# The weighted sum of two expert rows and its norms, written as a stage of its own

**Profile.** The page is one execution under the profiler, slowest core; times in us unless marked ns, Lnnn a source line. Parts: engine busy times, 40 slices in busy tenths (PEclk is TensorE's granted clock), DMA queues, the critical chain, the costliest instruction groups (busy, mean ns, idle before and its releaser), DMA issues. The chain is left out here.

```text
span 3669.4 us, 42539 instructions
## 1 busy us (share of the span) xinstructions
PE 3244.2 (88%) x16281; PEld 1613.8 (44%) x16281; DVE 1311.3 (36%) x2942; ACT 663.8 (18%) x1378; POOL 357.6 (10%) x438
## 2 busy tenths in 40 slices
PE   8988699949957899739999999898699999999998
PEld 5454344424544444324444444565434443444344
DVE  6442211133243111154999941264412122212222
ACT  1142122221321122120010021253101010101011
POOL 0122111130001111111000000023100000000000
PEclk9989799969978999859999999999799999999999
DMA  7861899732012999625334443782489999999995
GB/s 264 242 224 58 299 356 335 279 101 65 1 57 76 342 351 348 212 76 184 103 113 136 104 166 111 271 306 89 176 332 415 417 405 406 410 417 406 405 413 205
DMA packets 282783, 887.72 MB, mean 242 GB/s; under 512 B 35712, under 2 KB 75488, under 8 KB 233520
## 3 DMA queue, kind: packets, MB, share of 16 engines
q1 hardware_dynamic: 254160, 807.56, 58.5%
q0 software_dynamic: 28288, 77.91, 5.9%
q10 hardware_dynamic: 224, 0.79, 0.1%
HBM read 805.15 MB, written 80.99 MB: 241 GB/s over the span
## 5 line engine op out<-in xcount | busy, mean ns | idle before, releaser
L2841 PE MATMUL ec_gu<-ec_ring,ec_xg 128*64 128x512 f32 x2048 | 454.6, 595 | 0.9 <-ACT ec_xg L2993 0.9
L245 PE MATMUL proj_ps<-xT,proj_w 128*128 128x512 f32 x992 | 430.9, 596 | 0.0
L245 PE MATMUL proj_ps<-proj_w,xT 128*128 128x512 f32 (+2 forms) x896 | 360.1, 564 | 18.9 <-DMA proj_w<-in_w_in 18.9
L245 PEld LDWEIGHTS proj_ps<-xT,proj_w 128*128 128x128 f32 x992 | 189.3, 191 | 237.7 <-issue 237.4
L2841 PEld LDWEIGHTS ec_gu<-ec_ring,ec_xg 128*64 128x64 f32 x2048 | 142.1, 137 | 303.3 <-issue 303.3
L245 PEld LDWEIGHTS proj_ps<-proj_w,xT 128*128 128x128 f32 x896 | 172.1, 193 | 205.0 <-issue 155.9
L2870 PE MATMUL ec_yp<-ec_ring,ec_hT 128*64 128x512 f32 x1024 | 248.7, 636 | 0.0
L1151 PE MATMUL moe_gu_ps<-moe_w,moe_xg 128*64 128x512 f32 x1024 | 226.8, 595 | 17.7 <-ACT moe_xg L1266 17.7
L696 PE MATMUL mix_o<-mix_w,xT 128*128 128x512 f32 x384 | 174.5, 615 | 21.9 <-DMA mix_w<-in_w_out 21.9
L274 ACT ACTIVATE proj_o<-proj_ps 128x512 f32<-128x512 f32 (+1 forms) x120 | 70.8, 590 | 611.8 <-PE proj_ps L245 611.8
L2019 DVE SCALAR_TENSOR_TENSOR band_big<-proj_hit,proj_row,band_big 128x516 f32<-128x516 f32 x256 | 173.5, 750 | 2.4
(11 more groups left out here) (518 smaller groups left out, 3722.7 us busy)
## 6 DMA issues: line engine op xcount, KB each, us to landing
ec_ring<-in_w_gate SPq DMA_DIRECT2D x128, 1024.0 KB, 9.7
ec_ring<-in_w_up SPq DMA_DIRECT2D x128, 1024.0 KB, 11.9
ec_ring<-in_w_down SPq DMA_DIRECT2D x128, 1024.0 KB, 12.3
moe_w<-in_exp_w_gate SPq DMA_DIRECT2D x32, 2048.0 KB
moe_w<-in_exp_w_up SPq DMA_DIRECT2D x32, 2048.0 KB
moe_w<-in_exp_w_down SPq DMA_DIRECT2D x32, 2048.0 KB, 10.4
proj_w<-in_w_in SPq DMA_DIRECT2D x22, 2048.0 KB, 10.9
proj_w<-in_w_ada SPq DMA_DIRECT2D x16, 1536.0 KB
```

What stands on the lines that cost most here:

```text
L245: mm = nc.tensor.matmul(bank[0:jb["op"], 0:jb["ow"]], lhs, rhs, start=(k == 0), stop=(k == nk - 1))
L2841: mm = nc.tensor.matmul(gu_ps[n][half, :], xg[:, k, c0:c0 + CAP], w[:, m * D_FF + n * 512:m * D_FF + (n + 1) * 512], start=(k == 0), stop= ...
```

**Timings so far.**

- median of 3 runs: 3671.94 us (3667.67 to 3672.35)
- the profiled execution: 3671.13 us, span 3669.4 us
- TensorE busy: 88% of the span
- VectorE busy: 36%
- ScalarE busy: 18%
- GpSimd busy: 10%
- first and last instruction of `exp0` on the compute engines: 751.14 us, 793.90 us
- the first compute instruction of the next stage: 794.76 us
- last `xT` copy of `exp1` ends: 1617.40 us
- first compute instruction of the stage behind it: 1618.50 us

**Computes.**

```python
# first block, layers i = 0, 1 (D = 1024, 512 tokens)
x = layer_norm(ALPHA * x + moe(x, ...), ln_g[i, 1], ln_b[i, 1])
# second block, directly behind layer 1
h = rmsnorm(x, g_norm_mix) * (1.0 + sc1) + sh1
... = h @ w_in                     # h is used nowhere else
```

**Change tried.** A new function, `expert_sum`, takes the place of `closing(..., moe=...)`. Gain and shift of the norm that feeds `xT` come in as rows of 128 and are turned by TensorE to columns; they are applied by ScalarE as scale and bias of the copy from the turned banks to `xT`, in eight copies of 128 columns for each tile where two of 512 stood. VectorE goes on to the sum of the next tile before it finishes the tile before. In `exp1` the first norm's gain and shift are applied by VectorE in two combined operations, and the mean square of the second norm is taken by ScalarE. In `exp0` the rows of `x` leave the stage without gain and shift; these are applied to the rows by GpSimd in the scan. Blank lines and the declarations of the small tiles and semaphores are left out below.

```diff
+def expert_sum(nc, name, x, xT, ident, sbr, y, gain, shift, second=None, h=None):
+    posA, posB, wA, wB, _ = sbr
+    vecs = [gain, shift] if second is None else [second["gain"], second["shift"], second["one_plus"]]
+    src = x if second is None else h
+    with stage(nc, name) as st:
+        rows = [[st.sb(f"row{n}{t}", [P, D]) for t in range(NT)] for n in range(2)]
+        idx = [st.sb(f"idx{n}", [P, NT], U32) for n in range(2)]
+        g, b = (st.sb("g", [P, D]), st.sb("b", [P, D])) if second else (None, None)
+        crow, ccol, eps = st.sb("crow", [len(vecs) * KD, P]), st.sb("ccol", [P, len(vecs) * KD]), st.sb("eps", [P, 1])
...
+        with nc.Block() as block:
+            @block.sync
+            def _(sp):
+                for n, v in enumerate(vecs):
+                    sp.dma_start(crow[n * KD:(n + 1) * KD, :], v.rearrange("(k p) -> k p", p=P)).then_inc(vec_in, 16)
+                if second:
+                    sp.dma_start(g[:], bcast_rows(gain)).then_inc(gb_in, 16)
+                    sp.dma_start(b[:], bcast_rows(shift)).then_inc(gb_in, 16)
+            @block.gpsimd
+            def _(pool):
+                pool.wait_ge(idx_ready, 1)
+                for t in range(NT):
+                    for n in range(2):
+                        pool.indirect_dma_start(out=rows[n][t][:], out_offset=None, in_=y,
+                                                in_offset=bass.IndirectOffsetOnAxis(ap=idx[n][:, t:t + 1], axis=0)) \
+                            .then_inc(got[t], 16)
+            @block.tensor
+            def _(pe):
+                n_c = len(vecs) * KD
+                pe.wait_ge(vec_in, 16 * len(vecs))
+                nc.tensor.transpose(c_ps[:, 0:n_c], crow[:], ident[0:n_c, 0:n_c]).then_inc(c_turned, 1)
+                for n in range(2 * NT):
+                    t, r = n // 2, n % 2
+                    if r == 0:
+                        pe.wait_ge(hat_ready, t + 1)
+                    if n >= 4:
+                        pe.wait_ge(t_done, n - 3)
+                    for c in range(4):
+                        f = (4 * r + c) * P
+                        mm = nc.tensor.transpose(t_ps[n % 4][:, c * P:(c + 1) * P], src[:, t, f:f + P], ident[:])
+                    mm.then_inc(t_ready, 1)
+            @block.vector
+            def _(dve):
+                V = nc.vector
+                def total(t):
+                    dve.wait_ge(got[t], 32)
+                    dve.wait_ge(scaled, t + 1)
+                    V.scalar_tensor_tensor(rows[0][t][:], rows[1][t][:], wB[:, t:t + 1], rows[0][t][:], ALU.mult, ALU.add)
+                    V.drain()
+                    V.scalar_tensor_tensor(x[:, t, :], x[:, t, :], ALPHA, rows[0][t][:], ALU.mult, ALU.add)
+                    V.drain()
+                    for q in range(2):
+                        V.bn_stats(stats[:, t, q, :], x[:, t, q * 512:(q + 1) * 512])
+                    V.drain()
+                    V.bn_aggr(mv[:, t, :], stats[:, t, :, :].rearrange("p a b -> p (a b)"))
+                    V.drain()
+                    V.tensor_scalar(sq[:, t:t + 1], mv[:, t, 1:2], LN_EPS, None, ALU.add).then_inc(var_ready, 1)
+                def first(t):
+                    m, r = mv[:, t, 0:1], rstd[:, t:t + 1]
+                    dve.wait_ge(sq_done, t + 1)
+                    V.reciprocal(r, sq[:, t:t + 1])
+                    if second is None:
+                        V.drain()
+                        V.scalar_tensor_tensor(nmr[:, t:t + 1], m, -1.0, r, ALU.mult, ALU.mult).then_inc(rs_ready, 1)
+                        return
+                    if t == 0:
+                        dve.wait_ge(gb_in, 32)
+                    V.scalar_tensor_tensor(x[:, t, :], x[:, t, :], m, g[:], ALU.subtract, ALU.mult)
+                    V.drain()
+                    V.scalar_tensor_tensor(x[:, t, :], x[:, t, :], r, b[:], ALU.mult, ALU.add).then_inc(y_ready, 1)
+                def again(t):
+                    dve.wait_ge(sq2_done, t + 1)
+                    V.reciprocal(rstd2[:, t:t + 1], sq2[:, t:t + 1]).then_inc(rs2_ready, 1)
+                V.tensor_copy(idx[0][:], posA[:])
+                V.tensor_copy(idx[1][:], posB[:])
+                V.drain().then_inc(idx_ready, 1)
+                V.memset(eps[:], EPS2)
+                dve.wait_ge(c_turned, 1)
+                V.tensor_copy(ccol[:], c_ps[:, 0:len(vecs) * KD])
+                V.drain()
+                if second:
+                    V.scalar_tensor_tensor(ccol[:, 0:KD], ccol[:, 2 * KD:3 * KD], 1.0, ccol[:, 0:KD], ALU.add, ALU.mult)
+                    V.drain()
+                V.drain().then_inc(cols_ready, 1)
+                for t in range(NT + 1):
+                    if t < NT:
+                        total(t)
+                    if t >= 1:
+                        first(t - 1)
+                    if second and t >= 2:
+                        again(t - 2)
+                if second:
+                    again(NT - 1)
+            @block.scalar
+            def _(act):
+                def weigh(t):
+                    act.wait_ge(got[t], 32)
+                    nc.scalar.activation(rows[0][t][:], rows[0][t][:], ACT.Copy, scale=wA[:, t:t + 1]).then_inc(scaled, 1)
+                def root(t):
+                    act.wait_ge(var_ready, t + 1)
+                    nc.scalar.activation(sq[:, t:t + 1], sq[:, t:t + 1], ACT.Sqrt).then_inc(sq_done, 1)
+                def hat(t):
+                    act.wait_ge(rs_ready, t + 1)
+                    nc.scalar.activation(x[:, t, :], x[:, t, :], ACT.Identity, bias=nmr[:, t:t + 1], scale=rstd[:, t:t + 1]) \
+                        .then_inc(hat_ready, 1)
+                def square(t):
+                    act.wait_ge(y_ready, t + 1)
+                    nc.scalar.activation(h[:, t, :], x[:, t, :], ACT.Square, scale=D ** -0.5, accum_out=ms[:, t:t + 1])
+                    nc.scalar.drain()
+                    nc.scalar.activation(sq2[:, t:t + 1], ms[:, t:t + 1], ACT.Sqrt, bias=eps[:, 0:1]).then_inc(sq2_done, 1)
+                def hat2(t):
+                    act.wait_ge(rs2_ready, t + 1)
+                    nc.scalar.activation(h[:, t, :], x[:, t, :], ACT.Copy, scale=rstd2[:, t:t + 1]).then_inc(hat_ready, 1)
+                def columns(t):
+                    for r in range(2):
+                        n = 2 * t + r
+                        act.wait_ge(t_ready, n + 1)
+                        for c in range(4):
+                            k = 4 * r + c
+                            e = nc.scalar.activation(xT[:, k, t * P:(t + 1) * P], t_ps[n % 4][:, c * P:(c + 1) * P], ACT.Identity,
+                                                     bias=ccol[:, KD + k:KD + k + 1], scale=ccol[:, k:k + 1])
+                        e.then_inc(t_done, 1)
+                act.wait_ge(cols_ready, 1)
+                weigh(0)
+                for t in range(NT + 3):
+                    if t + 1 < NT:
+                        weigh(t + 1)
+                    if t < NT:
+                        root(t)
+                    if second is None:
+                        if 1 <= t <= NT:
+                            hat(t - 1)
+                        if 2 <= t <= NT + 1:
+                            columns(t - 2)
+                    else:
+                        if 1 <= t <= NT:
+                            square(t - 1)
+                        if 2 <= t <= NT + 1:
+                            hat2(t - 2)
+                        if t >= 3:
+                            columns(t - 3)
 def ln(gain, shift):
     return dict(kind="ln", eps=LN_EPS, gain=gain, shift=shift, one_plus=None)
 
@@ -1344,8 +1517,7 @@
             moe_experts(nc, f"moe{i}", x, ident, sbr, idx, oneh, slots, weights, y_dram, w, w_ready)
             nc.clear_and_free_semaphores(w_ready[0] + w_ready[1])
             nc.all_engine_barrier()
-    closing(nc, f"exp{i}", x, xT, ident, norms, alpha=ALPHA, h=h,
-            moe=dict(posA=sbr[0], posB=sbr[1], wA=sbr[2], wB=sbr[3], y=y_dram))
+    expert_sum(nc, f"exp{i}", x, xT, ident, sbr, y_dram, norms[0]["gain"], norms[0]["shift"], norms[1] if len(norms) > 1 else None, h)
 
 
 def memory_pairs(memq, mk, mv, xT):
@@ -1677,7 +1849,7 @@
                 zs_half(1)
 
 
-def mlstm_scan(nc, q, k, v, a_tok, e_tok, negm, sel, mask, hs):
+def mlstm_scan(nc, a, x, q, k, v, a_tok, e_tok, negm, sel, mask, hs):
 
     NH = ML_HEADS
     combos = [(d, h) for d in range(2) for h in range(NH)]
@@ -1688,6 +1860,7 @@
         diag = [st.sb(f"diag{r}", [P, NT, P]) for r in range(2)]
         dec = [st.sb(f"dec{r}", [P, S]) for r in range(3)]
         wt = [st.sb(f"wt{r}", [P, S]) for r in range(2)]
+        gain, shift, gs_in = st.sb("gain", [P, D]), st.sb("shift", [P, D]), st.sem("gs_in")
         rd = st.sb("rd", [P, 2, NT])
         rd2 = st.sb("rd2", [P, 2, NT])
         s_ps, b_ps = [st.ps(f"s{r}") for r in range(2)], [st.ps(f"b{r}") for r in range(2)]
@@ -1697,6 +1870,21 @@
```

(27 more changed lines are left out.)

**Predicted.** Both expert sums, alone between barriers with TensorE almost idle, were taken to count in full. Gains of 17 us (second) and 4 us (first), less 2 us in the scan, made 19 us: 3653 us, range 3643 to 3664.

**Effect.** The edit saved 0.69% of the run time.

The kernel now takes 3645.45 us (median of four runs, 3644.73 to 3646.63) against 3670.35 us (3667.67 to 3672.35) for the kernel before: 24.9 us less, a ratio of 0.9931 with a 95% interval from 0.9916 to 0.9945. The forecast was 3653 us, with a range from 3643 to 3664.

The account below looks back on a forecast made before the run.

Parts of the forecast that it names:

- Forecast for the second stage: Second expert sum: first sum near 1556, about 44 us to the last copy, stage end near 1600, 17 us less.
- The terms by engine: Second expert sum, per tile: VectorE 4.5 us for sum and statistics, about 2.8 us for two norm passes; ScalarE's copies 2.6 us.
- What the forecast named first as waste: Second expert sum before: VectorE runs one tile's two norms to their end before the next sum; no separate size given.
- Forecast for the first stage: First expert sum: 33.1 us from first sum to last copy becomes 29 to 30; in all 4 to 5 us less.
- Forecast of narrow copies at 0.32 us: Second expert sum, ScalarE: eight narrow copies at 0.32 us from start to start make 2.6 us a tile.
- The rival that put them at 0.6 us: Narrow copies cost 0.6 us, 16 us in all; with the scan holds, near 3684 us; chance of slower 0.03.
- Forecast of 2 us paid back in the scan: Scan: eight GpSimd passes of some 2.4 to 3.4 us come back, most should hide; 2 us allowed as loss.
- The rival in which each pass holds VectorE by 2.1 us in the scan: Scan: eight GpSimd passes cost 17 us in all; with the slower copies, near 3684 us; chance of slower 0.03.
- The sum: Whole kernel: 17 + 4 - 2 = 19 us less, 3653 us; chance of faster 0.91.

**Why the prediction held, and where its parts were off.**

**The main cause.** The kernel is 24.9 us faster chiefly because its second expert sum became 17.8 us shorter, 54.87 us in place of 72.65. Of these, 13.2 us lie between the first sum and the last copy (56.35 us before, 43.14 us after). The largest cause that a run shows there is that GpSimd's passes over the rows left the stage. Before, its passes over the first two tiles held VectorE's sums of the third and fourth: 3.36 us and 3.21 us for passes that take 1.28 and 1.22 us alone, twice over, 8.1 us in all. Cutting only GpSimd's passes to one column, in the kernel before with its order, statistics and loads, shortened the stretch from 56.35 to 47.38 us, 9.0 us; the four held passes and 0.8 us on two VectorE operations beside the third tile's passes account for all of it.

What share of the 13.2 us this is depends on the side from which it is taken. Putting two GpSimd passes for each of three tiles into the changed kernel lengthened its stretch by 4.3 us only, to 47.45 us. So with such passes in place the rest of the change, by itself, brought the stretch from 56.35 to 47.45 us, 8.9 us. Each part alone brings about 9 us and both together 13.2, not 18: in the changed order some GpSimd passes fall beside VectorE's statistics, which they don't hold, or while ScalarE's copies end the stage anyway, as a pass of 3.23 us did that ended 0.6 us before ScalarE took up its tile.

The Trainium skill says on the page "SBUF — State Buffer", section "Who interferes with whom", that a VectorE instruction with two SBUF inputs contends with a GpSimd instruction that reads SBUF, and that one with at most one such input does not outside the two-port modes. In the section "SBUF: two separate sides" of that page the Trainium skill says that whichever of the two starts first holds the shared ports for the whole instruction, and the other blocks. The runs agree: 3.21 us for two inputs in SBUF, ending 1.1 us after the GpSimd pass that began first, 1.29 us for the statistic beside a pass as alone, and 0.56 us for a product that reads PSUM, beside a pass as without.

**The rest of the second stage.** 4.5 us come ahead of the first sum: 2.7 us because the first row is weighed 9.44 us after the stage begins in place of 12.15, and 1.8 us because the first sum no longer waits for the fold of a spread vector. No run takes the spread loads out alone; in the traces the first row was weighed 11.4 us after the first gather began with five such loads beside it and 8.7 us with two. Once the passes are gone, the other 4.2 us of the stretch come from the order of the tiles and the squares on ScalarE together; the changed kernel with both undone took 47.71 us, 4.6 us more. They can't be split into two prices: the order alone undone cost 1.3 us, the squares alone 4.7 us, both 4.6 us.

**Forecast for the second stage: first sum near 1556, stretch 44 us, 17 us less.** It was 17.8 us less, with a stretch of 43.14 us. The first sum came 10.7 us after the stage's first instruction where it had been 15.2, which on the scale of the kernel before is 1556.5; the rows were sooner by 2.7 us, not by the 4 forecast. The terms by engine were near: VectorE's step of 7.05 us against the 7.3 us forecast, and the copies of all four tiles left to ScalarE at the end, 11.5 us against 10.4. Four steps and four tiles' copies at the forecast prices make 39.6 us; the 4.4 us up to 44 were not spelled out. Measured, VectorE was done after 28.6 us and ScalarE 14.5 us later, 3 us of which were not copies but the last square and norms. What the forecast named first as waste, that VectorE brings one tile to its end before the next, is worth little by itself once GpSimd's passes are gone: in the changed kernel with one tile after the other the step grew by 2.8 us and the stage by 1.3 us only, since the copies that had piled up on ScalarE then ran in VectorE's shadow. With the second sum alone put back the kernel took 3665.0 us, only 4.5 us less than the kernel before beside it (3669.5 us, interval 0 to 8 us): by the total time, too, the large share is this stage's.

**Forecast for the first stage: 4 to 5 us less.** It was 4.75 us: 1.0 us because the rows were in sooner, 3.7 us in the stretch from first sum to last copy, which took 29.41 us where 29 to 30 were forecast. No run splits the 3.7 us; in the trace before, GpSimd's passes held three VectorE operations in this stage by 5.7 us in all, and after the change no such pass is left in it.

**Forecast of narrow copies at 0.32 us.** They took 0.36 us, 2.88 us for eight against 2.6 us; a miss of 0.3 us a tile that the total can't show. The rival that put them at 0.6 us falls.

**Forecast of 2 us paid back in the scan: the step that failed.** The scan paid nothing. GpSimd's eight passes took 18.7 us in it, at 2.32 us each, and the VectorE products beside them kept their times; one input of each lies in PSUM, and the one kind of operation that was held, of four columns, has both in SBUF. From VectorE's 384-column product, early in the scan, to the first VectorE instruction of the next stage it took 71.12 us before and 71.10 us after, so the term that was put at 2 us measured nothing. The reason given for most of it to hide, that these products read PSUM, fits; the allowance for the rest was the error. The scan as a whole was 1.4 us shorter, by its first products (below), which no step foresaw. The rival in which each pass holds VectorE by 2.1 us in the scan falls.

**The sum.** 17.8, 4.75 and 1.4 us make 23.9 us of the measured 24.9, where 17, 4 and -2, 19 us, were forecast. Of the 5.9 us between forecast and measurement 3.4 us are the scan's, 0.8 us the second stage's and 0.75 us the first's; the last 1.0 us lies in stages that the change doesn't touch, where runs of one kernel differ by more. So the kernel ended at 3645.45 us, inside the range and near its fast end: all three stages gained more than forecast, and the 1.4 us of the scan were luck.

**What to carry to other kernels.**

Before an engine is given work because it is idle, look at what its operands share with its neighbours: GpSimd passes over SBUF that looked free took VectorE's passes with two SBUF inputs from 1.22 to 1.28 us up to 3.21 to 3.36 us, and cost nothing beside products that read PSUM. The same passes can be moved to a stage where VectorE works out of PSUM. Gains found by taking parts out one at a time need not add up: here two of 9 us made 13.2. And where two engines take turns, shortening the step of one moves the queue to the other: price the last engine's backlog at the end of the stage, not only the step.

**What the runs showed of the hardware that was not expected.**

The scan's first products come at another TensorE clock. Granted clock in the second and third stretch of 3 us from about the scan's begin, first of the kernel before (us, stretch length, then busy time and count of TensorE, its weight loads, VectorE, ScalarE and GpSimd, the clock, DMA share and GB/s):

```profile
959.00:962.00 3.00, 3.00 (x5) 1.32 (x4) 0.69 (x1) 1.38 (x5) 0.00 (x0) 0.50 0.00 0
962.00:965.00 3.00, 3.00 (x11) 1.97 (x10) 0.56 (x1) 0.40 (x1) 0.00 (x0) 0.70 0.00 0
```

And of the kernel after:

```profile
955.00:958.00 3.00, 3.00 (x6) 1.46 (x5) 0.69 (x1) 1.94 (x6) 0.00 (x0) 0.54 0.73 250
958.00:961.00 3.00, 3.00 (x14) 1.75 (x12) 0.56 (x1) 0.07 (x1) 2.94 (x2) 1.00 0.00 0
```

Both enter the scan after 1.45 us in which TensorE stood still; before, the mean falls to 0.50, the lower level of 1.2 GHz, for a whole stretch and is still at 0.70 in the next, and after it is at 0.54 for one and back at 1.00 in the next. The scan's first eight products of queries and keys took 6.34 us before and 4.97 us after. From VectorE's first masked rows to its 384-column product it is 6.27 us before and 6.28 us in the kernel before with GpSimd's passes in the second sum cut to one column, and 4.90 us in all six kernels that have the changed scan (after the change, and with order, squares, both, GpSimd's passes or the old second sum put back). So it goes with the changed scan in all eight profiles, and it accounts for the 1.4 us. It is not GpSimd's work: in the changed kernel the clock was at 0.76 from 957.5 to 958.0 us and at 1.00 from 958.0 on, and GpSimd's first pass begins at 958.06, when the clock had risen. Whether it is the two spread loads that run there at 250 GB/s or the code ahead was not tried and stays open.

In the kernel before with GpSimd's passes cut, a pass of a single column took 1.13 us beside a VectorE pass with two SBUF inputs, which ended just before it, and another took 0.19 us beside a statistic: the waiting goes both ways, and a tiny operation can wait for nearly the whole pass that it meets.
